# Retention q, k and v projections of the latent tokens: seven half-size products in place of eight

## The edit

For each head, and for q with k (f = 0) and v (f = 1), the product of the 512 latent tokens by 1024 features with a 1024 by 512 weight block is done in the Winograd form of Strassen's scheme: both operands are cut in quarters, seven products P1 to P7 of 256 by 512 by 256 are made from quarters and sums of quarters, and their results are summed to the four quarters of the output. The 128 context tokens are still projected in full (PR). VectorE makes four sums of the activations once (S1 to S4, kept in what was slot 4), four sums of the weights per head and block (T1, T3, T4 in place in the slot, T2 in the buffer of the gate), and combines results (u2, u3, C12, C21, C22); ScalarE copies P1, PR and C11; three sums are left to accumulation in a bank. Slots 0 and 1 take over what slot 4 held: the weights of v (looped heads), of the output projection, and the slices of the modulation. The factor DK ** -0.5 of k moves into the decay mask and the decay vector. New counters (`prod_no`, `add_no`, `copy_no`) number the products, sums and copies. In GpSimd the first decayed q waits for the last sum of v (C12), as its buffers hold P1 and u2 until then.

```diff
--- before.py
+++ after.py
@@ -57,8 +57,13 @@
+
+
+PROD = {name: i + 1 for i, name in enumerate(("P1", "PR", "P2", "P6", "P5", "P7", "P4", "P3"))}
+BANK_OF = {"P1": 1, "P2": 1, "P6": 2, "P7": 2, "P5": 0, "P3": 0, "P4": 3, "PR": 3}
+ADDS = {name: i + 1 for i, name in enumerate(("T1", "T2", "T3", "T4", "u2", "u3", "C22", "C21", "C12"))}
+COPIES = {"p1": 1, "PR": 2, "C11": 3}
 
 
 T_BANK = {0: (4, 6, 0, 2, 4), 2: (0, 0, 0, 0, 0)}
...
@@ -240,6 +260,34 @@
         t1 = R["t1"]
         yT = R["yT"].rearrange("p (b j n) -> p b j n", b=2, j=4)
         g1 = [R["g1"].rearrange("p (c d) -> p c d", c=2)]
+        qk4 = arena[:, 2048:4608].rearrange("p (c j t) -> p c j t", c=2, j=2)
+        XS = wr[:, 16384:20480].rearrange("p (s k t) -> p s k t", s=4, k=4)
+        T2 = R["sg"]
+        p1, u2, u3 = R["qd"], R["kd"], R["t1"]
+        X = {"A11": hT[:, 0:4, 0:256], "A12": hT[:, 4:8, 0:256], "A21": hT[:, 0:4, 256:512], "A22": hT[:, 4:8, 256:512],
+             "S1": XS[:, 0], "S2": XS[:, 1], "S3": XS[:, 2], "S4": XS[:, 3]}
+        X_OF = {"P1": "A11", "P2": "A12", "P3": "S4", "P4": "A22", "P5": "S1", "P6": "S2", "P7": "S3"}
+        W_OF = {"P1": "B11", "P2": "B21", "P3": "B22", "P4": "T4", "P5": "T1", "P6": "T2", "P7": "T3"}
+
+        def w_blocks(f, slot):
+
+            if f == 0:
+                w = ring(slot).rearrange("p (k c j n) -> p k c j n", k=KT, c=2, j=2)
+                b11, b12, b21, b22 = w[:, 0:4, :, 0, :], w[:, 0:4, :, 1, :], w[:, 4:8, :, 0, :], w[:, 4:8, :, 1, :]
+                t2 = T2.rearrange("p (k c n) -> p k c n", k=4, c=2)
+            else:
+                w = ring8(slot)
+                b11, b12, b21, b22 = w[:, 0:4, 0:256], w[:, 0:4, 256:512], w[:, 4:8, 0:256], w[:, 4:8, 256:512]
+                t2 = T2.rearrange("p (k n) -> p k n", k=4)
+            return {"B11": b11, "B12": b12, "B21": b21, "B22": b22, "T1": b11, "T2": t2, "T3": b12, "T4": b21}
+
+        def result(f, tau, c):
+
+            if f == 0:
+                return qk4[:, :, c, tau * 256:tau * 256 + 256]
+            return vv[:, 2 * tau:2 * tau + 2, c * 256:c * 256 + 256]
+
+        pair = lambda ap: ap.rearrange("p (c n) -> p c n", c=2)
         dist = R["S"][:, 0:512].rearrange("p (c n) -> p c n", c=4)
 
...
@@ -488,7 +536,7 @@
                 first = isinstance(h, int)
                 b = use_base(h)
                 if not first:
-                    sp.wait_ge(S("ada_done"), slices_done(h) - 3)
+                    sp.wait_ge(S("ada_done"), slices_done(h) - 1)
                 for off in (0, RH * DK):
                     at = off + h * DK
                     dst = ring8(0)[:, :, 0:DK] if off == 0 else ring8(0)[:, :, DK:2 * DK]
@@ -496,10 +544,12 @@
                     load(0, dst, src)
                 if not first:
                     sp.wait_ge(S("ada_done"), slices_done(h))
-                    load(4, ring(4).rearrange("p (j n) -> p j n", j=4), w_out[:, bass.ds(h * 4 - 4, 4), :])
+                    load(1, ring(1).rearrange("p (j n) -> p j n", j=4), w_out[:, bass.ds(h * 4 - 4, 4), :])
                 for s, off in ((1, 2 * RH * DK), (2, 2 * RH * DK + RH * DV), (3, 2 * RH * DK + 2 * RH * DV)):
                     if s == 1 and first:
                         sp.wait_ge(S("proj_done"), PRE)
+                    if s == 1 and not first:
+                        continue
                     if s == 2 and not first:
                         sp.wait_ge(S("proj_done"), b - 1)
                     if s == 3 and not first:
@@ -507,25 +557,24 @@
                     at = off + h * DV
                     load(s, ring8(s), w_ret[:, :, at:at + DV] if first else w_ret[:, :, bass.ds(at, DV)])
                 if first:
...
+                    sp.wait_ge(S("st_mm"), prod_no(h, 0, "P3"))
                     load_slice(0, 1, 0, SLOTS_FIRST[0])
-                    sp.wait_ge(S("proj_done"), b + 8)
+                    sp.wait_ge(S("st_mm"), prod_no(h, 1, "P3"))
                     load_slice(0, 1, 1, SLOTS_FIRST[1])
-                    sp.wait_ge(S("proj_done"), b + 13)
-                    load_slice(0, 1, 2, SLOTS_FIRST[2])
-                    for j in range(3, 8):
-                        before_j = max(i for i in range(j) if SLOTS_FIRST[i] == SLOTS_FIRST[j])
-                        sp.wait_ge(S("ada_done"), before_j + 1)
+                    for j in range(2, 8):
+                        sp.wait_ge(S("ada_done"), j - 1)
                         load_slice(0, 1 + j // 4, j % 4, SLOTS_FIRST[j])
                 else:
-                    sp.wait_ge(S("proj_done"), b + 8)
-                    load_slice(1, h - 1, 0, SLOTS_LOOP[0])
+                    at = 2 * RH * DK + h * DV
+                    sp.wait_ge(S("st_mm"), prod_no(h, 0, "P3"))
+                    load(0, ring8(0), w_ret[:, :, bass.ds(at, DV)])
                     sp.wait_ge(S("op_done"), h * 10)
                     load_slice(1, h - 1, 1, SLOTS_LOOP[1])
-                    sp.wait_ge(S("proj_done"), b + 13)
-                    load_slice(1, h - 1, 2, SLOTS_LOOP[2])
-                    sp.wait_ge(S("ada_done"), slices_done(h) + 2)
-                    load_slice(1, h - 1, 3, SLOTS_LOOP[3])
+                    sp.wait_ge(S("st_mm"), prod_no(h, 1, "P3"))
+                    load_slice(1, h - 1, 0, SLOTS_LOOP[0])
+                    for q in (2, 3):
+                        sp.wait_ge(S("ada_done"), slices_done(h) + q - 1)
+                        load_slice(1, h - 1, q, SLOTS_LOOP[q])
 
             head_loads(0)
             sp.dma_start(w_rt[:], a["w_router"].rearrange("(k p) e -> p k e", p=P)).then_inc(S("misc_in"), 16)
...
@@ -932,6 +985,59 @@
                         if t >= 2:
                             router(0, t - 2)
 
+            def products(h, f, slot):
+
+                first = isinstance(h, int)
+                B = w_blocks(f, slot)
+
+                def product(name, start):
+                    dst = bank[BANK_OF[name]]
+                    x_, w_ = X[X_OF[name]], B[W_OF[name]]
+                    for r in range(2):
+                        for k in range(4):
+                            lhs = w_[:, k, r, :] if f == 0 else x_[:, k, r * P:r * P + P]
+                            rhs = x_[:, k, :] if f == 0 else w_[:, k, :]
+                            mm = mmul(dst[:, r * 256:r * 256 + 256], lhs, rhs, start=(start and r == 0 and k == 0),
+                                      stop=(k == 3), skip_group_check=True)
+                    mm.then_inc(S("st_mm"), 1)
+
+                if f:
+                    pe.wait_ge(S("st_a"), copy_no(h, 0, "C11"))
+                elif not first:
+                    pe.wait_ge(S("proj_evac"), use_base(h) - 2)
+                product("P1", True)
+
+                if f:
+                    pe.wait_ge(S("st_d"), add_no(h, 0, "C21"))
+                elif not first:
+                    pe.wait_ge(S("ada_act"), h * 2 + 2)
+                if f == 0:
+                    w = ring8(slot)
+                    for j in range(4):
+                        for k in range(KT):
+                            mm = mmul(bank[3][:, tile_cols(j)], w[:, k, tile_cols(j)], hT[:, k, TS:T], start=(k == 0), stop=(k == KT - 1))
+                else:
+                    for k in range(KT):
+                        mm = mmul(bank[3][:], hT[:, k, TS:T], ring8(slot)[:, k, :], start=(k == 0), stop=(k == KT - 1))
+                mm.then_inc(S("st_mm"), 1)
+
+                pe.wait_ge(S("st_a"), copy_no(h, f, "p1"))
+                product("P2", False)
+
+                if f == 0 and not first:
+                    pe.wait_ge(S("proj_evac"), use_base(h) - 1)
+                pe.wait_ge(S("st_d"), add_no(h, f, "T2"))
+                product("P6", True)
+                if f == 0 and not first:
+                    pe.wait_ge(S("proj_evac"), use_base(h))
+                product("P5", True)
+                pe.wait_ge(S("st_d"), add_no(h, f, "u2"))
+                product("P7", False)
+                pe.wait_ge(S("st_a"), copy_no(h, f, "PR"))
+                product("P4", True)
+                pe.wait_ge(S("st_d"), add_no(h, f, "C22"))
+                product("P3", False)
+
             def head(h):
                 first = isinstance(h, int)
                 slices = SLICES_FIRST if first else SLICES_LOOP
@@ -940,26 +1046,15 @@
                 b = use_base(h)
 
                 pe.wait_ge(S("ring_full0"), full[0].next(2))
-                for j in range(4):
-                    for s, cols in enumerate((slice(0, TS), slice(TS, T))):
-                        bank_free(h, 2 * j + s)
-                        w = cols.stop - cols.start
-                        for k in range(KT):
-                            mm = mmul(bank[(2 * j + s) % 3][:, 0:w], ring8(0)[:, k, tile_cols(j)], hT[:, k, cols],
-                                      start=(k == 0), stop=(k == KT - 1))
-                        mm.then_inc(S("proj_done"), 1)
+                products(h, 0, 0)
                 if not first:
-                    out_proj(h)
-
```

(170 more changed lines are left out.)

11 lines of the change are left out of this document (5 added, 6 removed).

## What the kernel has to compute

```python
RET_HEADS = 4; RET_DK = 256; RET_DV = 512; RET_CHUNK = 128

def retention_mixer(h, w_in, decay_param, gn, w_out, s0_f, s0_b):
    ...
    q, k, v, g_f, g_b = jnp.split(h @ w_in, [hk, 2 * hk, 2 * hk + hv, 2 * hk + 2 * hv], axis=-1)
    ...
    k = heads(k, RET_DK) * (RET_DK ** -0.5)
    ...
    o_f, s_f = retention_scan(q, k, v, log_gamma[0], s0_f)
    o_b, s_b = retention_scan(flip(q), flip(k), flip(v), log_gamma[1], s0_b)
    ...
    y = jax.nn.silu(g_f) * head_layernorm(o_f, gn[0]) + jax.nn.silu(g_b) * head_layernorm(o_b, gn[1])
    return y @ w_out, s_f, s_b
```

## The kernel as it stood

| what | value |
|---|---|
| time, median of 3 runs | 1894.11 us (1892.34 to 1895.08) |
| the profiled execution's own time | 1893.15 us |
| its span in the profile | 1891.3 us |
| mean granted TensorE clock | 0.955 of full speed |
| TensorE matmul busy | 1730.6 us, 92% of the span |
| VectorE / ScalarE / GpSimd busy | 29% / 14% / 10% |
| chain that ended last, TensorE's share | 79% |
| chain, q and k projection (L948) | 7% |
| chain, v projection (L958) | 7% |
| chain, gate projection (L1014) | 15% |

### Its profile

One profiled execution on the slowest core, in us unless ns is written; L12 is line 12 of the kernel. 1 busy time (PEld: TensorE's weight loads), 2 busy tenths in 40 slices (PEclk: granted clock), 3 DMA queues, 4 the chain that ended last, 5 costly groups with the idle time before them and its releaser, 6 DMA issues.

```text
span 1891.3 us, 15823 instructions
## 1 busy us (share of the span) xinstructions
PE 1730.6 (92%) x5758; PEld 887.0 (47%) x5758; DVE 557.7 (29%) x1012; ACT 261.0 (14%) x556; POOL 185.4 (10%) x276
## 2 busy tenths in 40 slices
PE   4999999999999999999987999598999999779993
PEld 2544344444544445444454444254566665544441
DVE  1013312134122431134363333122233323423322
ACT  4100000000100001000120111131232231111111
POOL 1001010010000100001001222110000000012222
PEclk8999999999999999999987999798999999779997
DMA  9523272123411252111473999850000024649995
GB/s 340 195 83 140 95 256 89 45 89 123 155 44 44 89 184 93 44 44 45 142 283 131 340 343 343 258 151 0 23 4 23 7 56 145 214 136 339 343 343 146
DMA packets 159644, 282.23 MB, mean 149 GB/s; under 512 B 11460, under 2 KB 106456, under 8 KB 154472
## 3 DMA queue, kind: packets, MB, share of 16 engines
q1 hardware_dynamic: 144616, 236.39, 35.7%
q0 software_dynamic: 9536, 34.66, 7.2%
q10 hardware_dynamic: 5440, 10.49, 1.6%
HBM read 247.09 MB, written 34.42 MB: 149 GB/s over the span
## 4 chain that ended last, share of the span: by engine, by line
PE 79%; SPq 7%; DMA 5%; DVE 3%; issue 2%; ACT 1%; POOL 0%; ACTq 0%; DVEq 0%; POOLq 0%
PE banks L1014 15%; PE banks L948 7%; PE banks L1075 7%; PE banks L958 7%; PE banks L922 7%; PE banks L1183 4%; PE banks L1282 4%; PE banks L1092 3%; SPq L546 3%; PE banks L1006 3%; PE banks L998 3%; SPq L547 3%; PE banks L989 2%; DMA wr<-in_moe_w_down 2%; PE banks L832 2%; PE banks L1214 2%
## 5 line engine op out<-in xcount | busy, mean ns | idle before, releaser
L1014 PE MATMUL banks<-wr 128*128 128x512 f32 x640 | 281.3, 592 | 0.0
L1075 PE MATMUL banks<-wr,arena 128*128 128x512 f32 x512 | 231.8, 607 | 9.6 <-DMA wr<-in_moe_w_down 6.8
L1014 PEld LDWEIGHTS banks<-wr 128*128 128x128 f32 x640 | 119.4, 190 | 139.7 <-issue 139.7
L1075 PEld LDWEIGHTS banks<-wr,arena 128*128 128x128 f32 x512 | 96.8, 194 | 123.5 <-issue 121.9
L922 PE MATMUL banks<-wr,arena 128*128 128x512 f32 x320 | 142.6, 600 | 2.4 <-ACT arena L1383 2.4
L948 PE MATMUL banks<-wr 128*128 128x128 f32 (+1 forms) x512 | 141.0, 438 | 1.6 <-ACT wr L1363 1.6
L958 PE MATMUL banks<-wr 128*128 128x512 f32 x320 | 138.0, 592 | 0.0
L1092 PE MATMUL banks<-wr,arena 128*128 128x512 f32 x256 | 115.4, 593 | 0.9 <-ACT arena L1466 0.9
L948 PEld LDWEIGHTS banks<-wr 128*128 128x128 f32 x512 | 78.3, 192 | 65.4 <-issue 63.5
L958 PEld LDWEIGHTS banks<-wr 128*128 128x128 f32 x320 | 60.7, 190 | 76.1 <-issue 76.1
L922 PEld LDWEIGHTS banks<-wr,arena 128*128 128x128 f32 x320 | 60.2, 193 | 73.0 <-issue 71.6
(11 more groups left out here) (242 smaller groups left out, 1857.9 us busy)
## 6 DMA issues: line engine op xcount, KB each, us to landing
wr<-in_w_ada SPq DMA_DIRECT2D x24, 2048.0 KB, 7.5
wr<-in_moe_w_gate SPq DMA_DIRECT2D x32, 1024.0 KB, 13.1
wr<-in_moe_w_up SPq DMA_DIRECT2D x32, 1024.0 KB, 15.3
wr<-in_moe_w_down SPq DMA_DIRECT2D x32, 1024.0 KB, 15.7
wr<-in_ret_w_in SPq DMA_DIRECT2D x12, 2048.0 KB, 12.5
wr<-in_ret_w_in SPq DMA_DIRECT2D x8, 1024.0 KB, 11.5
wr<-in_ret_w_out SPq DMA_DIRECT2D x4, 2048.0 KB, 7.7
arena<-mod_rows_dram SPq DMA_DIRECT2D x14, 512.0 KB, 7.2
```

The costliest lines, as they stand in the source:

```text
L1014: mm = mmul(bank[(GATE + i) % 3][:], hT[:, k, tile_cols(t)], ring8(2 + r)[:, k, :], start=(k == 0), stop=(k == KT - 1))
L1075: mm = mmul(bank[2][:], xgT[:, e.par, k, :], expert_w(e.buf)[0][:, k].rearrange("p g f -> p (g f)"), start=(k == 0), stop=(k == KT - 1))
```

## Forecast, written ahead of the run

The prediction took TensorE to bound the kernel where the change acts: 1894.1 us less 27.5 us saved in eight blocks plus 2.5 us of new waits gives 1869 us, 8 times in 10 within 1863 to 1879 us.

## Timing with the edit

New time over old: 0.9877, so faster.

The changed kernel takes 1870.51 us (median of 4 runs, 1869.6 to 1873.76), the kernel before beside it 1893.94 us: a ratio of 0.9877, with a 95% interval of 0.9866 to 0.9889. By the ratio that is 23.3 us less, 21.0 to 25.4 us by the interval (the medians differ by 23.4 us). Timed again on another occasion it took 1874.07 us against 1894.47 us, a ratio of 0.9897 (0.988 to 0.9913), 19.5 us less by the ratio (the medians differ by 20.4 us). The two intervals overlap between 21.0 and 22.7 us. The profiled executions differ by 1891.3 - 1871.8 = 19.5 us.

What follows compares the result with a forecast made beforehand.

Steps and rivals of the forecast that it cites:

- TensorE bounds the kernel there, so TensorE time taken out comes off the end: First head: q and k one unbroken 34.88 us TensorE piece, v 34.34 us; TensorE savings shorten the kernel unless waits appear.
- A block saves 3.45 us, because 256 columns take half the time of 512: Latent part of each block: 27.5 us becomes 24.0 us at 0.214 us per 256-column instruction; eight blocks save 27.5 us.
- The rival that 0.256 us of a short run of such instructions was the true pace: Half-size products: 28.7 us a block, 1.2 us more than before, total about 1906 us; chance of slower 0.03.
- The sums and copies run beneath the products: Within each block: T1 and T2 end 2.5 us after PR, under P2's 3.4 us; T3, T4 and other sums also fit.
- no stall inside a block: Within each block of products, the VectorE sums were claimed to cause no TensorE stall.
- The second product waits for ScalarE's copy of the first, as ScalarE is held until the last head's states are saved: P2 after P1 and PR: TensorE stands about 1 us in two or three looped heads, 2 to 3 us in all.
- The sum: Whole kernel: 1894.1 - 27.5 + 2.5 = 1869 us.
- Weight loads in fewer slots have enough lead: Weight loads moved to fewer slots: each still has over 10 us of lead.

## Afterwards

### Why the prediction was right

The forecast was 1869 us (1863 to 1879), 25 us less, and 1870.51 us was measured. Its steps:

**TensorE bounds the kernel there, so TensorE time taken out comes off the end.** Right. q, k and v of one head were unbroken TensorE pieces of 34.3 to 36.6 us, v became one of 31.04 us, and the stretch of the four heads fell by 19.0 us in the first pair of traces while the rest of the kernel kept its 1014 us. The main cause of the measured 23.3 us is the one product in eight that is no longer computed, in eight blocks. With that product put back and all else of the change left in, the kernel took 1901.24 us, a ratio of 1.0034 (1.0021 to 1.0046) to the kernel before: one product is 3.45 us in a block and 27.6 us in all, and without its removal the change costs time.

**A block saves 3.45 us, because 256 columns take half the time of 512.** Nearly. A 256-column instruction is paced at 0.2158 us, where half of the 0.4293 us of 512 columns is 0.2146 us (the prediction took 0.214), and a block that waits for nothing went from 34.34 to 31.04 us, so it saves 3.30 us; eight blocks give 26.4 us, not 27.5 us (the prediction's 8 x 3.45 are 27.6, a slip of rounding). The 0.0012 us are not the work of the weight sums: with three of the four cut to a quarter a block stayed at 31.04 us. A cost of about 0.0023 us in each instruction, whatever its columns, would give them (an estimate from the two paces), and the 128-column instructions, at 7.14 / 64 = 0.1116 us, are above a quarter of 0.4293 us too; no run tests it. The rival that 0.256 us of a short run of such instructions was the true pace fell with the trace; it would have made the change a loss.

**The sums and copies run beneath the products.** Right for v in all heads and for q and k of the first, third and fourth: VectorE is busy 71 us more, each weight sum takes 1.22 us, and no wait for them stands in those blocks. Wrong in one place: "no stall inside a block" did not hold for q and k of the second head. VectorE stood ahead of its loop for a transfer of the gate row g1. That had cost nothing, as VectorE's first work in the loop was the output projection's, 41.6 us after the head's start. The change put the weight sums ahead of that, and TensorE waited 2.21 us for one of them, T2 (0.99 us in a second trace). The prediction looked at what each engine does in a head and not at what it waits for between two heads.

**The second product waits for ScalarE's copy of the first, as ScalarE is held until the last head's states are saved.** The mechanism was foreseen, about 1 us in two or three heads. It was 1.41 us in the third and 0.98 us in the fourth head, and none in the second, where TensorE starts its head 3 us later against ScalarE and its first product took 5.4 us at the low clock. With the restart behind each wait (3.30 us less what each of these stages saved) these two cost 1.7 and 1.2 us, within the 2 to 3 us forecast, and the wait for T2, which was not forecast, 2.5 us: 5.4 us in all, where the sum had 2.5 us. With ScalarE's wait for the saved states put behind its copy of the first product, and VectorE's wait for g1 behind its first weight sums, all three were gone from the trace, and the four heads took 4.1 to 5.4 us less; the times, 1867.74 against 1874.07 us, point the same way.

**The sum.** 26.4 - 5.4 = 21.0 us is what the traces give at the same clock, and a comparison with a trace of before at the same clock gives 20.8 and 22.0 us. The two timed ratios stand for 23.3 and 19.5 us, with the overlap of their intervals at 21.0 to 22.7 us. So the forecast of 25 us was too high by about 4 us: 1.1 us in the saving and 2.9 us in the waits, nearly all of it the wait for T2. That the median of the first timing came within 1.5 us of 1869 us is partly luck of the runs.

**Weight loads in fewer slots have enough lead.** Right: no TensorE wait in the four heads of the changed kernel is on a weight load, and the scores and ten steps of the third head take 119.14 us after 119.04 us.

### What to carry to other kernels

Where TensorE is the unbroken chain, a scheme that trades one product in eight for sums on idle engines pays nearly the product's own time, as long as each sum (here 1.22 us) is short beside a product (3.45 us) and the order of products leaves one or two between a sum's start and its use. New work early in a stage inherits every wait that the engine already had there: before such a change, list for each engine that gets work what it waits for at the start of the stage, and put the new work ahead of waits that it does not need. A wait of an engine off the path costs nothing until something on the path is made to depend on it: the 10 us that ScalarE stood while the states were saved were free before and cost 1.41 us of TensorE's time in the third head after.

### What the runs showed of the hardware

The granted clock of TensorE was low at the start of the second head in all seven traces, of the kernels before and after and of the runs between them, behind an idle time of 2.3 us and one short matmul (0.68 to 0.70 over 5.4 us, a mix of its two levels, 1.2 and 2.4 GHz). It cost 1.7 us there: q and k of that head took 36.57 us in the kernel before, those of the first head, at full clock and also behind a pause, 34.88 us. (In the third head, without a pause ahead of it, they took 34.61 us, so the restart itself is 0.27 us.) At the start of the first head, with 1.1 us of work (1.9 us in one trace) between idle times of 1.3 and 1.6 us ahead of it, the clock was low in six of the seven traces and not in the seventh, and two traces of one and the same kernel (not known to be of one chip) are 1.7 us apart (34.88 and 36.58 us). "And it's run-variable", the Trainium skill says of how many matmuls run at the lower clock at a kernel's start (TensorE: Matmul & The Clock Gate, "What's actually happening"); these two traces agree, for a place inside the kernel. A difference of 2 us between two traces needs a look at the clock of that stretch before it is given to a change.

Half as many columns leave the weight loads less to hide beneath, and they stayed hidden: 193 ns of load against 216 ns of matmul, with no gap in 24.18 us. The Trainium skill, in the same page, "Step-by-step: what each phase is for", tells of a load of the next weights that overlaps the running matmul and takes none of its read bandwidth; the trace agrees as to the overlap.
